# Differential attention: the mask product of each map moved directly behind its score product

### Which function is being tuned?

```python
def _diff_attention(q, k, v, lam):
    # q,k: (B,H,2,S,d); v: (B,H,S,2d) float32; lam scalar.   d = 64, S = 512, H = 4
    ...
    def block(bi):
        qb = lax.dynamic_slice_in_dim(q, start, Q_BLOCK, axis=3)
        s = jnp.einsum('bhcqd,bhckd->bhcqk', qb, k) * scale
        mask = k_chunk[None, :] <= q_chunk[:, None]
        p = jax.nn.softmax(jnp.where(mask, s, MASK_VALUE), axis=-1)
        attn = p[:, :, 0] - lam * p[:, :, 1]
        return jnp.einsum('bhqk,bhkv->bhqv', attn, v)
```

### What was edited?

The two loops over the maps become one. Before, the order on TensorE is score 0, score 1, mask 0, mask 1, with both banks opened first; after it, it is: open bank 0, score 0, mask 0, open bank 1, score 1, mask 1. The instructions and their operands are the same, and so is what the other engines do.

```diff
-                    n = (i + 1) * P
-                    maps = [open_bank(("score", s, m), (0 if wide and s % 2 else 4) + m, "act") for m in range(2)]
-                    for m, acc in enumerate(maps):
+                    for m in range(2):
+                        key = ("score", s, m)
+                        acc = open_bank(key, (0 if wide and s % 2 else 4) + m, "act")
+                        n = (i + 1) * P
                         rows = slice(m * HD, (m + 1) * HD)
                         mm(acc[:, 0:n], bqT[rows, h, i * P:(i + 1) * P], bkT[rows, h, 0:n], start=True, stop=False)
-                    for m, acc in enumerate(maps):
-                        close_bank(("score", s, m), mm(acc[:, n - P:n], ident_bf[:, :], diff_mask[:, :],
-                                                       start=False, stop=True))
+                        close_bank(key, mm(acc[:, n - P:n], ident_bf[:, :], diff_mask[:, :], start=False, stop=True))
```

### What does the profiler show before the change?

The page is one execution under the profiler, slowest core; times in us unless marked ns, Lnnn a source line. Parts: engine busy times, 40 slices in busy tenths (PEclk is TensorE's granted clock), DMA queues, the critical chain, the costliest instruction groups (busy, mean ns, idle before and its releaser), DMA issues.

```text
span 1555.6 us, 19761 instructions
## 1 busy us (share of the span) xinstructions
PE 1448.1 (93%) x7532; PEld 1215.6 (78%) x7532; DVE 503.7 (32%) x1116; ACT 530.1 (34%) x873; POOL 496.3 (32%) x213
## 2 busy tenths in 40 slices
PE   6999989669999999999979999879799999999997
PEld 5898877457988888877878888767688888888875
DVE  3355452655311111010663444353344111110104
ACT  4533224543323222211244555444513322323120
POOL 4222121204344443534133222111223444344340
PEclk9999999799999999999989999988899999999999
DMA  6210102102233323322122111003021332323211
GB/s 225 82 55 28 55 28 82 55 1 82 82 92 98 107 83 95 114 89 83 55 82 82 55 55 55 28 1 109 28 82 55 108 106 84 108 69 134 88 61 55
DMA packets 136469, 118.07 MB, mean 76 GB/s; under 512 B 5428, under 2 KB 112052, under 8 KB 136376
## 3 DMA queue, kind: packets, MB, share of 16 engines
q1 hardware_dynamic: 136376, 116.82, 23.9%
HBM read 114.71 MB, written 2.10 MB: 75 GB/s over the span
## 4 chain that ended last, share of the span: by engine, by line
PE 80%; DVE 9%; ACT 7%; issue 3%; DMA 1%; POOL 0%; ACTq 0%; DVEq 0%; POOLq 0%; SPq 0%
PE banks L455 23%; PE banks L457 23%; PE banks L456 23%; PE banks L892 2%; PE banks L910 2%; PE banks L725 2%; ACT w_hi L1007 1%; PE banks L744 1%; PE banks L526 1%; ACT p_fox L1256 1%; PE banks L901 1%; DVE xT_lo L1308 1%; DVE fox_ms L1563 1%; DVE o_even L1433 1%; PE banks L856 1%
## 5 line engine op out<-in xcount | busy, mean ns | idle before, releaser
L967 POOL TENSOR_TENSOR w_lo<-w_raw,w_hi 128x1024 fp32r<-128x1024 f32 (+1 forms) x209 | 496.1, 2396 | 1022.6 <-ACT w_hi L1007 1022.6
L455 PE MATMUL banks<-xT_lo,w_hi 128*128 128x512 f32 (+2 forms) x912 | 344.5, 378 | 4.1 <-DVEq L1310 4.0
L456 PE MATMUL banks<-xT_hi,w_lo 128*128 128x512 f32 (+2 forms) x912 | 342.0, 375 | 0.0
L457 PE MATMUL banks<-xT_hi,w_hi 128*128 128x512 f32 (+2 forms) x912 | 341.9, 375 | 0.0
L1007 ACT ACTIVATE w_hi<-w_raw 128x2048 fp32r<-128x2048 f32 (+1 forms) x107 | 200.0, 1869 | 214.1 <-PE banks L457 177.4
L455 PE MATMUL banks<-w_lo,xT_hi 128*128 128x512 f32 (+1 forms) x608 | 222.5, 366 | 10.4 <-ACT o_fox L1029 3.9
L456 PE MATMUL banks<-w_hi,xT_lo 128*128 128x512 f32 (+1 forms) x608 | 214.7, 353 | 0.0
L457 PE MATMUL banks<-w_hi,xT_hi 128*128 128x512 f32 (+1 forms) x608 | 214.6, 353 | 0.0
L455 PEld LDWEIGHTS banks<-xT_lo,w_hi 128*128 128x128 f32 (+1 forms) x912 | 172.5, 189 | 34.7 <-issue 5.0
L457 PEld LDWEIGHTS banks<-xT_hi,w_hi 128*128 128x128 f32 (+1 forms) x912 | 172.2, 189 | 31.1
L456 PEld LDWEIGHTS banks<-xT_hi,w_lo 128*128 128x128 f32 (+1 forms) x912 | 172.5, 189 | 30.0
(11 more groups left out here) (177 smaller groups left out, 1416.8 us busy)
## 6 DMA issues: line engine op xcount, KB each, us to landing
w_raw<-in_ffn_w_dram SPq DMA_DIRECT2D x92, 512.0 KB, 4.2
w_raw<-in_ffn_w_dram SPq DMA_DIRECT2D x20, 1024.0 KB, 4.9
w_raw<-in_fox_w_in_dram SPq DMA_DIRECT2D x16, 1024.0 KB, 5.5
w_raw<-in_even_w_in_dram SPq DMA_DIRECT2D x14, 1024.0 KB, 5.0
w_raw<-in_even_w_out_dram SPq DMA_DIRECT2D x4, 1024.0 KB, 5.0
w_raw<-in_fox_w_out_dram SPq DMA_DIRECT2D x4, 1024.0 KB, 6.4
x_res<-in_x_dram SPq DMA_DIRECT2D x4, 512.0 KB, 8.0
out_dram<-x_res SPq DMA_DIRECT2D x4, 512.0 KB, 2.6
```

The source lines that it names most:

```text
L455: mm(acc, l_hi, r_lo, start=first, stop=False)
L456: mm(acc, l_lo, r_hi, start=False, stop=False)
L457: return mm(acc, l_hi, r_hi, start=False, stop=final)
L967: ins = nc.gpsimd.tensor_tensor(w_lo[c % RING][:, a:a + n], w_raw[c % RAW][:, a:a + n], w_hi[c % RING][:, a:a + n].bitcast(F32), ALU.subtract)
```

### How fast was the old version?

| What | Value |
|---|---|
| time before, median of 3 runs | 1559.19 us (1557.43 to 1559.38) |
| profiled execution, its own time | 1557.43 us |
| its span | 1555.6 us |
| TensorE (PE) busy | 1448.1 us, 93% |
| PE weight loads (PEld) | 1215.6 us, 78% |
| VectorE (DVE) busy | 503.7 us, 32% |
| ScalarE (ACT) busy | 530.1 us, 34% |
| GpSimd (POOL) busy | 496.3 us, 32% |
| chain that ended last | PE 80%, DVE 9%, ACT 7%, issue 3%, DMA 1% |
| the 32 score products (L823), from | 249.4 to 325.4 us |
| the 32 mask products (L825), from | 249.8 to 326.0 us |

### What happened to the run time?

New time over old: 1.0062, so slower.

| | before | after |
|---|---|---|
| time, median | 1558.99 us (1557.43 to 1559.38) | 1571.01 us (1567.56 to 1571.85) |
| ratio, 95% interval | | 1.0062 (1.0044 to 1.0081) |
| span of the profiled execution | 1555.6 us | 1569.4 us |
| TensorE busy | 1448.1 us | 1475.1 us |
| chain that ended last | PE 80%, DVE 9%, ACT 7% | PE 82%, DVE 8%, ACT 6% |

The changed kernel is slower by 0.6%, 9.7 us by the ratio. The ratio rests on all thirteen executions of the changed kernel, which lay between 1565.15 and 1571.85 us; the medians in the table rest on four, and they are 12.0 us apart. The profiled execution took 1571.26 us. In the changed kernel the score product is L824 and the mask product L825.

What follows compares the result with a forecast made beforehand. The prediction saw the chain on TensorE up to about 282 us, later mostly on VectorE; 2.2 + 0.5 for serial pairs less 0.7 for masks gave 2.0 us, from 1559.2 to 1561.2 us, within 1558.3 to 1564.6.

Steps and rivals of the forecast that it cites:

- The mechanism: Score products of the two maps: their 64-row halves overlap today, and a 128-row mask between them ends the overlap.
- the price of a serial pair: Score products: 0.43, 0.86, 1.30 and 1.72 us for 128 to 512 columns, 1.34 us more a head.
- The masks: Mask products, 0.23 us back to back: apart, each load can hide behind score products, perhaps 0.1 back per pair, 0.7 in all.
- Nine of the sixteen pairs: Score pairs off the chain: they mostly end while VectorE is busy before the maximum; the other seven lie on the chain.
- way to a slower end: Attention stage: pairs behind VectorE surface too and masks return nothing, 5.4 us, 1564.6 us; slower was given 0.37.

### Why was the prediction wrong?

The main cause of the 9.7 us: a mask product on all 128 rows, put between the two 64-row score products of a step (the pair), ends their running side by side and makes TensorE enter the 64-row form (64*128 in the trace, rows by columns of the array) twice. With the masks rewritten as 64-row products and the changed order kept, the time was 1557.14 us, 0.9994 of before (0.9986 to 1.0003), and the 512-column step took 1.12 us instead of 2.33. With both PSUM banks opened first, as before the change, the new order still cost 0.72%.

- The mechanism was forecast rightly: the halves overlapped before, and the mask between them ended that.
- The step that failed is the price of a serial pair. The forecast took it as twice a lone 66-row product of the later attention (0.43 and 0.65 us at 256 and 384 columns) and charged nothing for entering the 64-row form; today's pair, 0.63 and 0.85 us, it read as two products that overlap only in part. Alone between 128-row products, a 64-row score product took 0.42, 0.63, 0.84 and 1.05 us at 128 to 512 columns, as long as the pair before. So the overlap had been complete, and splitting added 2.94 us a head (0.42 + 0.63 + 0.84 + 1.05) where the forecast had 1.34.
- The 66-row price itself holds, for a product that enters no new form. With both maps on the same rows, so that the second product follows the first in the same form, it added 0.43, 0.64 and 0.85 us at 256 to 512 columns. A lone product's 0.63, 0.84 and 1.05 us are about 0.2 us more each: the entry, which the pair before paid once and the changed kernel pays twice. In the trace the weight load of a score that enters the form starts together with the product, while the load of one that follows in the same form runs 0.42 us ahead of it. Whether the 0.2 us are that load (0.19 us) or something else is not shown.
- The masks were to give back 0.1 us a step, since each would load behind a score product. They took more: 0.16 and 0.18 us in the chain against 0.23 for the two before. With scores and masks, a step grew by 0.51 to 1.14 us, 3.32 us a head.
- How this splits was measured with both maps on the same rows, which loses the overlap but adds no change of form: 6.4 us by the ratio (4.1 to 8.6). Step by step it is 0.43, 0.64 and 0.85 us for the overlap at 256, 384 and 512 columns, and 0.29 to 0.30 for the second entry, masks included. The Trainium skill (TensorEngine Tiling (Array Packing), Key Properties) says that tiles load and multiply in parallel and that a change of tiling mode drains the engine. The trace agrees with the first, with 1.05 us for one product and 1.06 for the pair; the 0.3 us for the second entry fit the second, but no run shows a drain by itself.
- Nine of the sixteen pairs were to stay hidden behind VectorE's work, which left the later half of the steps about 0.4 us of loss. The changed order in steps 8 to 15 alone cost 7.0 us (4.7 to 9.3), in steps 0 to 7 alone 5.6 (4.1 to 7.2). Before, the masks of the last three steps ended 0.16, 0.58 and 1.65 us ahead of VectorE's maximum. With steps 8 to 15 changed, these steps grew by 0.64, 1.94 and 1.15 us, the later ones also started late, and the three maxima waited 0.66, 1.57 and 1.35 us for their masks. In the changed kernel the pairs of the last three steps are on the chain.
- The forecast's way to a slower end named the right thing, pairs that surface and masks that return nothing, but it multiplied a price that was too small: 5.4 us where the steps hold 4 x 3.32 = 13.3 us at the full clock. Of these 8.4 us are left at the end of the stage; part was absorbed by waits that TensorE had anyway. At 248 to 348 us its waits for VectorE's mix of the maps went from 4.9 us to none.
- The clock was not in the forecast. Between 290 and 312 us the granted clock was 0.50, the lower of the two levels (1.2 GHz of 2.4), where before had 0.66, and 0.70 against 0.96 up to 338 us. Ahead of the fall, at about 290 us, TensorE had waited 1.9 us for ScalarE's exponential; a wait of 3.5 us for the gate came in the low stretch. The clock cannot be the whole cause: the first eight steps lost 4.2 us before it fell. What it adds in the later half is not separated, since the kernel with steps 8 to 15 changed also had less clock than before at 312 to 338 us, 0.81 against 0.96. The 5.4 us that the profiled execution lost behind the stage, 4.2 of them in the odd layer's attention, are not explained.

### What carries over to other kernels?

Two matmuls on opposite halves of the array's rows are worth keeping neighbours: nothing that needs all rows should stand between them, or it should be rewritten for the same half. When a small matmul is priced from a row of another, look at what stands ahead of each in the two traces: here the price was right for a product that follows in the same form, and short by 0.2 us for one that changes the form. And when an experiment changes a buffer's size, run the size change alone beside it.

### What did the runs show of the hardware that was not expected?

A product of 64 rows alone between 128-row products (1.05 us at 512 columns) took as long as the pair of them (1.06); as the second of two on the same rows it added 0.85.

With the changed order and 64-row masks the second map's score started together with the first's, although the first map's mask stands between them in the program and started only at 261.00 us. The first 0.1 us of that step show two records at 260.03, one of each score, since the second record of a lone product starts 0.53 us behind its first:

```profile
260.03 0.70 PE L824 MATMUL banks<-bkT,bqT 64*128 64x512 f32 x2
```

The Trainium skill (TensorE: Matmul & The Clock Gate, Part 3: Packing small matmuls — row/col tiling) says that matmuls start strictly in program order. This trace shows a later one on the other half of the rows ahead of an earlier one, and the measurement decides here.

Moving all buffers behind the mask tile by 128 bytes, with nothing else changed, cost 0.60% (0.46 to 0.74). Its attention stage ended where before's did (last turn at 348.1 us against 348.0), so the loss lies behind it. A part shows in the feed-forward products that read a moved buffer (hT_hi and hT_lo, 1056 of them): together they were busy for 422.2 us against 416.8, with a median of 393 ns against 389. Why they take longer there was not tried.
